# A hybrid attention layer on eight cores: another order of units, evictions, conversions and softmax steps from score unit 12 on

### What is the reference?

```python
def hybrid_layer(xn, w_in, ..., w_br_nsa, w_br_dil, w_out):
    proj = jnp.einsum('bsd,dc->bsc', xn, w_in)
    q_n, kv_n, g_n, z_n, qkv_d, z_d, mg = jnp.split(proj, offs, axis=-1)
    ...
    o_nsa = nsa_attention(...)            # 8 heads: selected, window and compressed keys, gated
    o_nsa = o_nsa.reshape(B, S, NSA_WIDTH) * jax.nn.silu(z_n)
    o_dil = dilated_attention(...)        # 8 heads: three dilated windows, merged
    o_dil = o_dil.reshape(B, S, DIL_WIDTH) * jax.nn.silu(z_d)
    mg = jax.nn.sigmoid(mg.reshape(B, S, 2, D_MODEL))
    merged = (mg[:, :, 0] * jnp.einsum('bsc,cd->bsd', o_nsa, w_br_nsa)
              + mg[:, :, 1] * jnp.einsum('bsc,cd->bsd', o_dil, w_br_dil))
    return jnp.einsum('bsd,de->bse', merged, w_out)

def reference(x, ...):
    xn = rmsnorm(x, norm_g[0])
    h = x + hybrid_layer(xn, ...)
    return rmsnorm(h, final_g)
```

### Which lines change?

Nothing is computed otherwise. From `S12` on the words of `ORDER` stand in another order (the first three lines of the diff are only broken elsewhere). All that touches the last three score units and the tail is in this cut. Further up, PV14 to PV16 and the dense halves near them trade places. In the whole string 15 chunks are cut by `Wp` where it was 9, so six conversions go from DVE to POOL.

```diff
-S12 E K0.1:1 T11 L11 Wh X12 O9 N12 PV10 V0.0:0 Wl Wl
-S13 V0.0:1 L12 Wh PV11 E T12 N13 V0.1:0 V0.1:1 X13 O11 T13
+S12 E K0.1:1 T11 L11 Wh X12 O9 N12 PV10 V0.0:0 Wl Wl Wp L12 Wh V0.0:1
+S13 E PV11 T12 N13 V0.1:0 X13 V0.1:1 O11 T13
...
-S21 O17 T20 O19 E PV19 X21 K3.0:0 G2 L20 K3.0:1 Wl K3.1:0 E Wh K3.1:1 Wl N21 E Wh V1.3:0 V1.3:1
-S22 Wh T21 Wl PV20 X22 Wh BRnsa.0:0 L21 N22 Wl E O21 BRnsa.0:1 Wp Wh PV21 Wh T22 X23
-S23 Wl Wh Wp MG2:0 N23 Wh MG3:0 PV22 Wh Wh L22 Wh T23 MG2:1 MG3:1 Wl Wl PV23 Wl Wh Wh Wl E L23 E Wp BRdil.0:0 Wl Wp
-    BRdil.1:0 O23 BRdil.0:1 Wh BRdil.1:1 G3 BRnsa.1:0 Wl Wh TB Wl Wh E Wh Wl E MT0 MT1 ME0 E BRnsa.1:1 Wp WO.1:0 Wh MT2 Wh
-    ME1 Wl WO.0:0 MT3 Wl WO.1:1 ME2 Wh WO.0:1 Wl WO.0:2 ME3 WO.0:3 Wh Wl WO.1:2 Wh Wl WO.1:3 Wh Wl E E
+S21 O17 E L20 T20 K3.0:0 X21 O19 E G2 PV19 K3.0:1 Wl E K3.1:0 Wh Wl N21 E K3.1:1 Wl V1.3:0 Wh Wh V1.3:1
+S22 T21 PV20 Wp BRnsa.0:0 Wh X22 L21 N22 Wp O21 E BRnsa.0:1 PV21 Wh
+S23 T22 Wp X23 Wh N23 Wh Wh Wh Wh MG3:0 MG2:0 Wh PV22 L22 Wp T23 MG3:1 MG2:1 Wl Wl Wl Wl Wh PV23 Wp Wh BRdil.0:0 L23 E
+    Wl O23 Wh BRdil.1:0 BRdil.0:1 Wp BRnsa.1:0 BRdil.1:1 MT0 G3 E Wh Wh Wl BRnsa.1:1 Wl TB Wh Wl E Wp E ME0 E Wh WO.1:0 Wl
+    MT1 ME1 MT2 Wh WO.0:0 Wl MT3 WO.0:1 WO.1:1 WO.0:2 Wh WO.0:3 ME2 Wl ME3 Wl Wh WO.1:2 WO.1:3 Wl Wh Wh Wl E E
```

More of the change, by code:

```diff
@@ L125 @@
 ORDER = """
[L126 to L129, removed]
+F F F F F F F F F F F F F GB F FQ0 GC F F SQ0 GD F Wh F NM0 Wl XT0 F XU0 F NM1 VN7:0 SQ1 FQ1 F F Wl Wh XT1 SQ2 NM2 F F
+    XU1 F E SQ3 F NM3 F VN7:1 VN3:0 XT2 E SQ4 NM4 VN3:1 XT3 VN4:0 VN4:1 Wh SQ5 Wl NM5 Wl Wh E GW XT4 SQ6 E VN5:0 SQ7 NM6
+    VN5:1 NM7 Wh XT5 Wl Wl Q0:0 VN6:0 VN6:1 Wh XT6 XT7 Q0:1 Kslc.0:0 E Wh Kslc.0:1 Wl Kslc.1:0 E E QE0 E QT0 Kslc.1:1 Wh
+    VT:0 Wl VT:1
 S0 Wl Wh E VTE VTT Ck.1:0 Wh N0 X0 E L0
@@ L141 @@
 S11 X11 PV9 T10 L10 Q1:1 Wh N11 Wl E
-S12 E K0.1:1 T11 L11 Wh X12 O9 N12 PV10 V0.0:0 Wl Wl
-S13 V0.0:1 L12 Wh PV11 E T12 N13 V0.1:0 V0.1:1 X13 O11 T13
[L144 to L150, removed]
-S21 O17 T20 O19 E PV19 X21 K3.0:0 G2 L20 K3.0:1 Wl K3.1:0 E Wh K3.1:1 Wl N21 E Wh V1.3:0 V1.3:1
-S22 Wh T21 Wl PV20 X22 Wh BRnsa.0:0 L21 N22 Wl E O21 BRnsa.0:1 Wp Wh PV21 Wh T22 X23
-S23 Wl Wh Wp MG2:0 N23 Wh MG3:0 PV22 Wh Wh L22 Wh T23 MG2:1 MG3:1 Wl Wl PV23 Wl Wh Wh Wl E L23 E Wp BRdil.0:0 Wl Wp
-    BRdil.1:0 O23 BRdil.0:1 Wh BRdil.1:1 G3 BRnsa.1:0 Wl Wh TB Wl Wh E Wh Wl E MT0 MT1 ME0 E BRnsa.1:1 Wp WO.1:0 Wh MT2 Wh
-    ME1 Wl WO.0:0 MT3 Wl WO.1:1 ME2 Wh WO.0:1 Wl WO.0:2 ME3 WO.0:3 Wh Wl WO.1:2 Wh Wl WO.1:3 Wh Wl E E
+S12 E K0.1:1 T11 L11 Wh X12 O9 N12 PV10 V0.0:0 Wl Wl Wp L12 Wh V0.0:1
+S13 E PV11 T12 N13 V0.1:0 X13 V0.1:1 O11 T13
+S14 L13 X14 PV12 N14 Z0:0 E Wh PV13
+S15 T14 Wh L14 X15 Wl V0.2:0 N15 Wp Z0:1 Wh T15 PV14 Wp L15 V0.2:1 QT1 V0.3:0 E E QE1 Wh V0.3:1 Z1:0 O13 E Wl Wh
+S16 Wh Wh Wp ZT0 Wp X16 N16 Z1:1 O15
+S17 PV15 T16 E K2.0:0 L16 K2.0:1 X17 Wh Wh N17 G0 ZT1 G1
+S18 E PV16 T17 X18 K2.1:0 N18 L17 Wp Wl K2.1:1
+S19 L18 PV17 E T18 Wh V1.0:0 V1.0:1 X19 Wp N19 E T19 PV18 Wh Wl
+S20 Wh Wh V1.1:0 X20 Wl MG1:0 V1.1:1 N20 Wl E MG1:1 Wp V1.2:0 L19 E V1.2:1 Wh Wh
+S21 O17 E L20 T20 K3.0:0 X21 O19 E G2 PV19 K3.0:1 Wl E K3.1:0 Wh Wl N21 E K3.1:1 Wl V1.3:0 Wh Wh V1.3:1
[3 more added lines that the diff above has]
+    MT1 ME1 MT2 Wh WO.0:0 Wl MT3 WO.0:1 WO.1:1 WO.0:2 Wh WO.0:3 ME2 Wl ME3 Wl Wh WO.1:2 WO.1:3 Wl Wh Wh Wl E E
 """
```

### What did one profiled run look like?

How to read it: one execution, slowest core, us unless ns; L and a number is a source line. 1 busy time by engine, 2 the same in 40 slices (tenths; PEclk the granted TensorE clock), 3 DMA queues, 4 the chain that set the end, 5 groups by cost and what they waited for, 6 DMA issues and landing times.

```text
span 315.3 us, 4867 instructions; the slowest of 8 cores (313.4 to 315.3 us)
## 1 busy us (share of the span) xinstructions
PE 303.5 (96%) x1822; PEld 268.5 (85%) x1822; DVE 224.8 (71%) x414; ACT 204.2 (65%) x344; POOL 43.5 (14%) x40
## 2 busy tenths in 40 slices
PE   6999999999999999999999999999999999998992
PEld 4999988889988888888999999889999888787771
DVE  4889933858876978789687838656712557887994
ACT  3789647723744574865865665888554377897752
POOL 2020600000000001000000063330033100446400
PEclk9999999999999999999999999999999999999997
DMA  7967490310110350405402351522306406989901
GB/s 173 295 219 262 148 328 4 88 47 2 61 72 13 122 178 6 133 20 161 155 18 117 112 168 57 202 68 69 133 0 202 133 2 179 300 279 299 337 7 67
DMA packets 16360, 41.24 MB, mean 131 GB/s; under 512 B 1665, under 2 KB 7969, under 8 KB 16210
## 3 DMA queue, kind: packets, MB, share of 16 engines
q1 hardware_dynamic: 14832, 37.03, 37.0%
q0 software_dynamic: 1008, 2.83, 2.8%
q10 hardware_dynamic: 498, 1.09, 1.1%
HBM read 40.42 MB, written 0.52 MB: 130 GB/s over the span
## 4 chain that ended last, share of the span: by engine, by line
PE 87%; DVE 6%; ACT 3%; DMA 2%; issue 2%; ACTq 0%; DVEq 0%
PE ps L580 21%; PE ps L582 20%; PE ps L581 20%; PE ps L812 6%; PE ps L781 5%; PE ps L769 3%; PE ps L768 3%; PE ps L602 3%; DMA xt<-in_x 2%; PE ps L726 1%; DVE wl L1084 1%; DVE blocks L1125 1%; PE ps L820 1%; ACT ka L916 1%; ACT prob L1033 0%
## 5 line engine op out<-in xcount | busy, mean ns | idle before, releaser
L580 PE MATMUL ps<-wh,xh 128*128 128x256 f32 (+1 forms) x220 | 69.7, 317 | 0.2
L581 PE MATMUL ps<-wl,xh 128*128 128x256 f32 (+1 forms) x220 | 68.3, 310 | 0.0
L582 PE MATMUL ps<-wh,xl 128*128 128x256 f32 (+1 forms) x220 | 68.2, 310 | 0.0
L580 PE MATMUL ps<-xh,wh 128*128 128x512 f32 (+2 forms) x136 | 52.6, 387 | 0.0
L885 ACT ACTIVATE wh<-raw 128x1024 fp32r<-128x1024 f32 x47 | 48.7, 1053 | 5.9 <-PE ps L582 5.7
L582 PE MATMUL ps<-xh,wl 128*128 128x512 f32 (+2 forms) x136 | 51.4, 378 | 0.0
L581 PE MATMUL ps<-xl,wh 128*128 128x512 f32 (+2 forms) x136 | 51.3, 377 | 0.0
L1084 DVE TENSOR_TENSOR wl<-raw,wh 128x1024 fp32r<-128x1024 f32 x38 | 46.9, 1249 | 0.2
L580 PEld LDWEIGHTS ps<-wh,xh 128*128 128x128 f32 x220 | 41.9, 191 | 2.8 <-issue 0.3
L582 PEld LDWEIGHTS ps<-wh,xl 128*128 128x128 f32 x220 | 41.9, 190 | 2.3
L581 PEld LDWEIGHTS ps<-wl,xh 128*128 128x128 f32 x220 | 42.0, 191 | 1.9
(11 more groups left out here) (228 smaller groups left out, 499.1 us busy)
## 6 DMA issues: line engine op xcount, KB each, us to landing
raw<-in_w_chunks SPq DMA_DIRECT2D x50, 512.0 KB, 4.4
xt<-in_x SPq DMA_DIRECT2D x8, 512.0 KB, 5.5
over_h<-in_w_chunks SPq DMA_DIRECT2D x6, 512.0 KB, 6.0
over_l<-in_w_chunks SPq DMA_DIRECT2D x6, 512.0 KB, 7.0
w<-in_w POOLq DMA_DIRECT2D x1, 1024.0 KB, 9.4
table<-in_tab_slc POOLq DMA_DIRECT2D x1, 512.0 KB, 3.7
table<-in_tab_dil ACTq DMA_DIRECT2D x1, 512.0 KB, 4.0
x_own<-in_x POOLq DMA_DIRECT2D x1, 512.0 KB, 4.4
```

What stands on the lines that cost most here:

```text
L580: nc.tensor.matmul(dst, lh, rh, start=first, stop=False, skip_group_check=True)
L581: nc.tensor.matmul(dst, lh, rl, start=False, stop=False, skip_group_check=True)
L582: return nc.tensor.matmul(dst, ll, rh, start=False, stop=last, skip_group_check=True)
```

### How long did it take before?

| | before |
|---|---|
| time, median of 3 runs | 317.45 us (316.9 to 317.55) |
| time of the profiled execution | 317.37 us |
| its span, slowest core (core 5) | 315.3 us |
| spans of the eight cores | 313.4 to 315.3 us |
| granted TensorE clock of the cores | 0.994 to 0.999 |
| PE matmul busy | 303.5 us (96%) |
| DVE busy | 224.8 us (71%) |
| ACT busy | 204.2 us (65%) |
| POOL busy | 43.5 us (14%) |

### Did it help?

Slower: a run takes 1.3% more time than it did.

The changed kernel takes 321.66 us (median of 5 runs, 321.27 to 322.39), the kernel before 317.45 us in the same runs: ratio 1.0133, 95% interval 1.011 to 1.0155, 4.2 us slower. The prediction was 316.75 us, with a range up to 318.3 us. In the profiled run of one of the six experiments further down, cores 2 and 3 ran at a granted clock of 0.81 from about 270 us on, a disturbance of that run; they are left out there.

A forecast was written before the change was run, and what follows sets the result against it. TensorE was taken as the bound, busy for all of 240 to 260 us, so only its idle time could be won: minus 0.6, minus 0.3 at best, plus 0.2, in sum minus 0.7 us, to 316.75 us (range 315.7 to 318.3).

The forecast's parts named there:

- The 1.06 us wait of TensorE (PE) behind the last score unit: PE idle ahead of BRdil.0:1, from PV23 over fold, gate and parts; claimed to stay, with only two half units as filler.
- the 0.30 us wait at the output projection: PE idle at the last output projection, ended by a DVE cut; DVE giving cuts to POOL wins 0.3 us at best.
- the scores of unit 23, put ahead of the transpose of unit 22: Four matmuls of S23 between PV21 and T22 fill PE's 0.59 us wait for N22 on ACT: minus 0.6 us.
- the new stalls in the full stretch: Small PE stalls where evictions and steps move in the stretch TensorE keeps busy; 0.2 us put against the gain.
- The 0.54 us ahead of the values of unit 20: PE idle ahead of PV20, ending with V1.3's eviction; claimed to stay, as the words leading there keep their order.
- six cuts move to POOL: Six conversions go from 1.25 us each on DVE to 2.56 us on POOL.
- The way to the slower side: Tail: POOL cuts 1.3 us later delay matmuls or raw-buffer loads in branch projections; about 318.8 us; chance of slower 0.22.

### Why was the prediction wrong?

**The main cause.** The kernel became 4.2 us slower because, in the new order of its tail, GpSimd (POOL) cuts chunks into their low parts exactly when VectorE (DVE) has instructions with two SBUF inputs on the critical path, and such an instruction stands still until the cut ends. With three of these POOL cuts made small (8 of 1,024 columns) and every word of the new order in place, the kernel took 318.2 us against 317.5 us before: 3.5 of the 4.2 us gone. The first two cuts alone were worth 1.9 us (319.76 us), the third alone 1.8 us (319.83 us). The same three chunks were cut by POOL before the change too; only their time against DVE's moved. With the old order put back for the last two score units and the tail alone, and all work done, the kernel took 318.1 us. These two kernels are still 0.7 and 0.9 us slower than the kernel before was beside them (317.5 and 317.17 us); for that no cause is shown. The Trainium skill, page "SBUF — State Buffer", section "Who interferes with whom", states this as a rule: a `tensor_tensor` with both inputs in SBUF contends with GpSimd's reads, the first to issue holds the shared port for its whole instruction, and a `tensor_reduce` does not contend. The traces agree on all three: adds of 2.58 us instead of 0.42 us behind a POOL cut, one of 0.43 us that began 0.13 us ahead of such a cut, and a fold of 0.68 us under a running one.

**Step: the 1.06 us wait of TensorE (PE) behind the last score unit, ahead of the second half of the dilated branch, "stays".** This step failed. It grew to 2.72 us. I had checked that PE has the same two half units to fill it with, and not what DVE and POOL do on the way. Before the change POOL's second cut ended 3.0 us after the last value matmuls (PV23) began (289.22 against 286.26 us), when it touched the first output add for about 0.2 us; in the new order it ended 4.3 us after (290.41 against 286.14 us). It held that add for 0.7 us, and the POOL cut ahead of it held a DVE cut for 1.1 us, so that the fold of the output began 0.8 us late: 1.5 us in sum. With these two cuts small the wait was 1.20 us, which is the same 1.5 us less. The small rest against 1.06 us lies with the order: behind the adds DVE now pauses for 0.46 us where it was 0.11 us, also with small cuts, and why is open. Why POOL's cuts came later is read from the trace, and no run tested it by itself: the first began 2.5 us before PV23 and not 3.25 us before, when ACT had its high part ready, and stood 1.0 us behind a DVE cut where it had been 0.5 us.

**Step: the 0.30 us wait at the output projection shrinks, as DVE gives cuts to POOL.** It failed in sign. That wait went, but one of 0.6 to 2.15 us, by core, stood at the first output projection, behind an add of the merge of the two branches that took 2.57 us. With the third POOL cut small it was gone on all cores. Giving work to POOL near DVE's chain was counted as relief only. Putting one DVE cut back behind the merge freed the add and not the kernel (322.15 us): the cut then stood behind POOL, and took 3.42 us on the slowest core.

**Step: the scores of unit 23, put ahead of the transpose of unit 22, fill 0.59 us.** Right in direction and too large in size: the wait fell to 0.17 us, a gain of 0.4 us. The stretch from the first score to PV23 became 0.2 us shorter, so the new stalls in the full stretch, put at 0.2 us, were of that order. The 0.54 us ahead of the values of unit 20 stayed, as said. The order above unit 22 gained nothing by itself: with the old order from there on, that stretch was 0.4 us longer than before the change.

**Step: six cuts move to POOL.** Wrong: three do (POOL's instructions went from 40 to 43). I took one group of the page for all of the engine's cuts.

**The way to the slower side** was named as a late cut that its matmul or the load of its raw buffer waits for, 318.8 us. POOL was the right engine and the wait the wrong one. No matmul of the tail waited for a POOL cut by the trace; DVE did. The price was set as the 1.3 us by which POOL is slower than DVE, while each such stand cost what was left of a POOL cut of 2.4 us, and there were three of them in the tail (1.1, 0.7 and 2.15 us).

**The clock** was in no step. It fell to 0.50 (1.2 GHz) for about 3 us on every core, after PE's idle time. This was a smaller part of the loss than it looks. Where nothing hid it, it cost 1.3 us (25.2 against 23.9 us from BRdil.0:1 to the end, between cores of the kernel with the third cut small). With both idle stretches filled with matmuls the clock stayed at 1.00, and the kernel still took 321.22 us. All eight cores then needed 26.0 us for that stretch; in the changed kernel the six on which the clock had fallen behind the first wait needed 25.9 to 26.2 us, as PE there ran slowly into the next wait for DVE.

### What carries over to other kernels?

Where GpSimd shares elementwise work with VectorE, read the two timelines side by side around the critical chain, and ask of each VectorE instruction there whether it has two SBUF inputs and which GpSimd instruction may be running then. An order of words fixes neither: the side that wins can change with 0.2 us, and between cores of one launch. Before a wait is said to stay, follow every instruction on the chain that ends it, and the engine that can make one of them stand still; and count an engine's work on the page's first part, not by one group.

### What did the hardware show that I had not expected?

- In every row read, the start alone decided who stood still, and by 0.1 us: an add of 0.42 us that began just behind a POOL cut took 2.57 or 2.58 us on all eight cores of the changed kernel. It works in both directions: POOL's cut takes 2.40 us when free, and 3.40 us when it begins just behind a DVE cut.
- A PE wait of 2.7 us, or in the kernel with the first two cuts small one of 1.2 us and one of 2.15 us, was followed by a stretch at 1.2 GHz on some cores and on others not, with the same order of work. With 1.98 us of matmuls put into the 2.7 us, it never was.
